# The samples' state update of a recurrent head: three products over uneven rows, or four products of 32 rows and 256 columns

### What does this kernel compute?

```
def gla_chunk(S0, q, logf, k, v):
    bcum = jnp.cumsum(logf, axis=1)
    ...
    b_end = bcum[:, -1]
    kd = k * jnp.exp(b_end[:, None] - bcum)
    S = jnp.exp(b_end)[..., None] * S0 + jnp.einsum('bshk,bshv->bhkv', kd, v)
    return S, o
```

### Which lines change?

The samples' positions are laid out so that each of the four groups of 32 rows holds two samples of its own. `by_pairs` takes positions 256 + 16 g to 287 + 16 g for group g (the groups overlap by 16), and `M2` keeps rows 16 to 31 of each group, by sample. ACT copies these columns of V and K into `V2` and `K2`, PE transposes them instead of, or beside, the plain last 80, and the state update becomes four products of 32 rows and 256 columns.

```diff
+        UPDATE = (BA[0][:, P:3 * P], BM[0][:, 0:2 * P], BM[1][:, 0:2 * P], BO[:, 0:2 * P])
...
+        def by_pairs(t):
+
+            x = t[:, 2 * P:2 * P + 4 * LS]
+            return bass.AP(x.tensor, x.offset, [list(x.ap[0]), [2 * LS, 4], [1, 4 * LS]])
...
# ScalarE
+                    if j == 6:
+                        e.wait_ge(evac, ph.group(i, 2) + 1 + BANK_CREDIT)
+                        sc.activation(V2[:].rearrange("p (g x) -> p g x", g=4), by_pairs(V), ACT.Copy).then_inc(v_paired, 1)
                     if j == 8:
...
-                        sc.activation(TV[:, 0:2, :], BO[:, 0:256].rearrange("p (a n) -> p a n", a=2), ACT.Copy)
-                        sc.activation(TV[0:80, 2, :], BO[0:80, 256:384], ACT.Copy).then_inc(tv_copied, 1)
+                        sc.activation(TV[:, 0:3, :], BO[:, 0:384].rearrange("p (a n) -> p a n", a=3), ACT.Copy)
+                        sc.activation(TV[0:80, 3, :], BO[0:80, 384:512], ACT.Copy).then_inc(tv_copied, 1)
                     if j == 9:
+                        e.wait_ge(lv_ready, i * LVR + 9)
+                        sc.activation(K2[:].rearrange("p (g x) -> p g x", g=4), by_pairs(K), ACT.Copy).then_inc(k_paired, 1)
...
             def keys_taken(i):
                 e.wait_ge(kt, i + 1)
-                sc.activation(TK[:, 0:2, :], BM[0][:, 0:256].rearrange("p (a n) -> p a n", a=2), ACT.Copy)
-                sc.activation(TK[0:80, 2, :], BM[0][0:80, 256:384], ACT.Copy).then_inc(tk_copied, 1)
+                sc.activation(TK[:], BM[0][:, 0:384].rearrange("p (a n) -> p a n", a=3), ACT.Copy).then_inc(tk_copied, 1)
...
-                    e.wait_ge(u_ready, i * 3 + 3)
+                    e.wait_ge(u_ready, i + 1)
# GpSimd
-                gp.tensor_tensor(TVM[0:80], TV[0:80, 2:3, :].to_broadcast([80, NS // 2, P]),
-                                 M4[0:80].unsqueeze(2).to_broadcast([80, NS // 2, P]), ALU.mult).then_inc(tvm, 1)
+                gp.tensor_tensor(TVM[:], TV[:, 2:3, :].to_broadcast([P, 2, P]), M2[:].unsqueeze(2).to_broadcast([P, 2, P]), ALU.mult) \
+                    .then_inc(tvm, 1)
# VectorE, chain
-                    kv, at = (BM[0], u) if u < 2 else (BM[1], u - 2) if u < 6 else (BO, u - 6)
+                    kv, at = UPDATE[u // 2], u % 2
# TensorE, level
+                if s == 0:
+                    e.wait_ge(s_done, i * NS + NS)
# TensorE, head, j == 7
-                        for k in range(3):
-                            w = min(P, T - k * P)
-                            ins = pe.transpose(BO[0:w, k * P:(k + 1) * P], V[:, k * P:k * P + w], ident[:])
-                        ins.then_inc(vt, 1)
+                        for k in range(2):
+                            pe.transpose(BO[:, k * P:(k + 1) * P], V[:, k * P:(k + 1) * P], ident[:])
+                        pe.transpose(BO[0:T - 2 * P, 3 * P:4 * P], V[:, 2 * P:T], ident[:])
+                        e.wait_ge(v_paired, n)
+                        pe.transpose(BO[:, 2 * P:3 * P], V2[:], ident[:]).then_inc(vt, 1)
# TensorE, keys_turned
-                for k in range(3):
-                    w = min(P, T - k * P)
-                    ins = pe.transpose(BM[0][0:w, k * P:(k + 1) * P], K[:, k * P:k * P + w], ident[:])
-                ins.then_inc(kt, 1)
+                for k in range(2):
+                    pe.transpose(BM[0][:, k * P:(k + 1) * P], K[:, k * P:(k + 1) * P], ident[:])
+                e.wait_ge(k_paired, i + 1)
+                pe.transpose(BM[0][:, 2 * P:3 * P], K2[:], ident[:]).then_inc(kt, 1)
# TensorE, end_of, j == 1
-                    for out, r0, rn, m0, mn in ((BM[0], 0, 32, 0, 2), (BM[1], 32, 32, 0, 4), (BO, 64, 16, 2, 2)):
-                        ins = pe.matmul(out[:, 0:mn * P], TK[r0:r0 + rn, 2, :],
-                                        TVM[r0:r0 + rn, m0:m0 + mn, :].rearrange("p m v -> p (m v)"), start=True, stop=True)
-                        ins.then_inc(u_ready, 1)
+                    for g in range(4):
+                        rowsl = slice(32 * g, 32 * g + 32)
+                        ins = pe.matmul(UPDATE[g], TK[rowsl, 2, :], TVM[rowsl].rearrange("p m v -> p (m v)"), start=True, stop=True)
+                    ins.then_inc(u_ready, 1)
```

More of the change, by code:

```diff
@@ L217, in build @@
         xin, rows = union(at_u, ("xin", [P, 3, D]), ("rows", [P, 9, P]))
-        (XA, CT, IG, AA, HH, GA, Q, FZ, V, GB, SB, K, FM, QF, W, OB, TK, TV, TVM, WR, SS, SR, FE, FT, AV, AL, EM, M4, SEL, OT, QS) = union(
+        (XA, CT, IG, AA, HH, GA, Q, FZ, V, GB, SB, K, FM, QF, W, OB, TK, TV, TVM, WR, SS, SR, FE, FT, AV, AL, EM, M2, SEL, OT, QS, K2, V2) = union(
             at_u, ("XA", [P, 363]), ("CT", [P, 363]), ("IG", [P, T]), ("AA", [P, T]), ("HH", [P, T]), ("GA", [P, T]),
             ("Q", [P, T]), ("FZ", [P, T]), ("V", [P, T]), ("GB", [P, T]), ("SB", [P, T]), ("K", [P, 3 * P]),
[L221 to L224, removed]
+            ("FM", [P, T]), ("QF", [P, T]), ("W", [P, T]), ("OB", [P, T]), ("TK", [P, 3, P]), ("TV", [P, 4, P]),
+            ("TVM", [P, 2, P]), ("WR", [P, 2, P]), ("SS", [P, NS, P]), ("SR", [P, P]), ("FE", [P, NS]),
+            ("FT", [P, 368]), ("AV", [P, 2, AVW]), ("AL", [P, T - 2 * P]), ("EM", [P, 339]), ("M2", [P, 2]), ("SEL", [P, 8 * LS]), ("OT", [P, P]),
+            ("QS", [P, 2 * P]), ("K2", [P, P]), ("V2", [P, P]))
         slot_bytes = 2 * T * 4
@@ L303, in build @@
         past_read, past_copied_out, past_q = sem("past_read"), sem("past_copied_out"), sem("past_q")
+        v_paired, k_paired = sem("v_paired"), sem("k_paired")
         u_ready, s_done, inter = sem("u_ready"), sem("s_done"), sem("inter")
@@ L1128, in _ @@
                 v.tensor_copy(SEL[:, (4 + j) * LS:(5 + j) * LS], ident[:, 24 * (j + 1):24 * (j + 1) + LS])
-            for r0, u0 in ((0, 0), (32, 2), (64, 4)):
-                own = ident[r0:r0 + 32, CH + u0 * LS:CH + (u0 + 4) * LS].rearrange("p (m w) -> p m w", w=LS)
-                ins = v.tensor_reduce(M4[r0:r0 + 32], own, mybir.AxisListType.X, ALU.add)
+            own = ident[:].rearrange("p (g m w) -> p m g w", g=4, w=LS)
+            for m in range(2):
+                ins = v.tensor_reduce(M2[:, m:m + 1], own[:, 2 + m], mybir.AxisListType.XY, ALU.add)
             ins.then_inc(masks_made, 1)
@@ L1286, in chain @@
             def chain(i):
-                e.wait_ge(u_ready, 3 * i + 3)
+                e.wait_ge(u_ready, i + 1)
                 e.wait_ge(inter, i + 2)
                 for u in range(NS):
-                    kv, at = (BM[0], u) if u < 2 else (BM[1], u - 2) if u < 6 else (BO, u - 6)
+                    kv, at = UPDATE[u // 2], u % 2
                     v.scalar_tensor_tensor(out=SS[:, u, :], in0=SS[:, u, :], scalar=FE[:, u:u + 1],
@@ L1810, in end_of @@
                     pe.matmul(BO[:, P:TP], TV[:, 1, :], AV[:, 1, 0:P + CH], start=False, stop=True)
-                    pe.matmul(BO[:, 2 * P:T], TV[0:80, 2, :], AL[0:80], start=False, stop=True, skip_group_check=True)
+                    pe.matmul(BO[:, 2 * P:T], TV[0:80, 3, :], AL[0:80], start=False, stop=True, skip_group_check=True)
                     ins = pe.matmul(BO[:, TP:T], OT[:], SEL[:], start=False, stop=True, skip_group_check=True)
```

### What did one profiled run look like?

One profiled execution on the slowest core, in us unless ns is written; L12 is line 12 of the kernel. 1 busy time (PEld: TensorE's weight loads), 2 busy tenths in 40 slices (PEclk: granted clock), 3 DMA queues, 4 the chain that ended last, 5 costly groups with the idle time before them and its releaser, 6 DMA issues.

```text
span 2721.9 us, 55557 instructions
## 1 busy us (share of the span) xinstructions
PE 2684.2 (99%) x20675; PEld 2641.5 (97%) x20675; DVE 1587.1 (58%) x2651; ACT 1178.8 (43%) x1534; POOL 452.3 (17%) x533
## 2 busy tenths in 40 slices
PE   7999999999999999999999998999999999999998
PEld 7999999999999999999999997999999999999998
DVE  7666666665554455655556657565554556455554
ACT  5554455333433343435554344544433344334444
POOL 2333343330000000070003571310000000000023
PEclk9999999999999999999999999999999999999999
DMA  6544444555545554445454531555555555555543
GB/s 173 143 136 134 138 139 128 161 152 148 145 136 144 145 144 142 134 140 145 141 143 139 153 96 46 151 146 148 147 145 153 148 148 145 149 153 150 149 137 117
DMA packets 738481, 383.04 MB, mean 141 GB/s; under 512 B 13464, under 2 KB 734660, under 8 KB 738404
## 3 DMA queue, kind: packets, MB, share of 16 engines
q1 hardware_dynamic: 723088, 367.96, 47.7%
q0 software_dynamic: 2560, 7.29, 1.1%
q10 hardware_dynamic: 12756, 6.69, 0.8%
HBM read 373.31 MB, written 8.57 MB: 140 GB/s over the span
## 4 chain that ended last, share of the span: by engine, by line
PE 96%; DVE 3%; ACT 0%; issue 0%; DMA 0%; SPq 0%; DVEq 0%; ACTq 0%
PE banks L1660 31%; PE banks L1661 30%; PE banks L1662 30%; PE banks L1726 0%; PE banks L1940 0%; DVE m L1535 0%; DVE m L1537 0%; DVE m L1536 0%; DVE wl L1085 0%; DMA xin<-in_x_sample 0%; DVE h L1141 0%; PE banks L1823 0%; PE banks L1821 0%; DVE X L1140 0%; PE banks L1731 0%
## 5 line engine op out<-in xcount | busy, mean ns | idle before, releaser
L1085 DVE TENSOR_TENSOR wl<-raw,wh 128x1024 fp32r<-128x1024 f32 x708 | 897.9, 1269 | 788.4 <-ACT wh L508 787.3
L1660 PE MATMUL banks<-h,wh 128*128 128x336 f32 (+2 forms) x3648 | 1156.3, 317 | 2.2 <-DVE wl L1136 2.2
L508 ACT ACTIVATE wh<-raw 128x1024 fp32r<-128x1024 f32 x708 | 748.9, 1058 | 919.6 <-PE banks L1662 896.6
L1661 PE MATMUL banks<-h,wh 128*128 128x336 f32 (+2 forms) x3648 | 1146.1, 314 | 0.0
L1662 PE MATMUL banks<-h,wl 128*128 128x336 f32 (+2 forms) x3648 | 1144.2, 314 | 0.0
L1660 PEld LDWEIGHTS banks<-h,wh 128*128 128x128 f32 x3648 | 685.6, 188 | 12.0 <-issue 7.9
L1661 PEld LDWEIGHTS banks<-h,wh 128*128 128x128 f32 x3648 | 685.7, 188 | 1.7
L1662 PEld LDWEIGHTS banks<-h,wl 128*128 128x128 f32 x3648 | 685.5, 188 | 0.0
L1660 PE MATMUL banks<-act,wh 128*128 128x336 f32 (+2 forms) x1872 | 588.5, 314 | 0.6 <-DVE act L1327 0.6
L1661 PE MATMUL banks<-act,wh 128*128 128x336 f32 (+2 forms) x1872 | 585.3, 313 | 0.0
L1662 PE MATMUL banks<-act,wl 128*128 128x336 f32 (+2 forms) x1872 | 584.8, 312 | 0.0
(11 more groups left out here) (387 smaller groups left out, 1651.0 us busy)
## 6 DMA issues: line engine op xcount, KB each, us to landing
raw<-in_w_up SPq DMA_DIRECT2D x172, 512.0 KB, 3.9
raw<-in_w_gate SPq DMA_DIRECT2D x172, 512.0 KB, 3.9
raw<-in_w_down SPq DMA_DIRECT2D x160, 448.0 KB, 3.6
raw<-in_w_in_e SPq DMA_DIRECT2D x96, 512.0 KB, 4.0
raw<-in_w_out_e SPq DMA_DIRECT2D x32, 512.0 KB, 3.9
raw<-in_w_down SPq DMA_DIRECT2D x32, 512.0 KB, 3.9
raw<-in_w_in_c SPq DMA_DIRECT2D x16, 512.0 KB, 3.8
raw<-in_w_glu_v SPq DMA_DIRECT2D x16, 512.0 KB, 3.9
```

What stands on the lines that cost most here:

```text
L508: sc.activation(wh[:, j % RING, :], raw[:, j % RING, :], ACT.Copy).then_inc(rounded, 1)
L1085: v.tensor_tensor(wl[:, j % RING, :], raw[:, j % RING, :], wh[:, j % RING, :].bitcast(F32), ALU.subtract) \
L1660: pe.matmul(out, whi, hi, start=first and k == 0, stop=False)
L1661: pe.matmul(out, whi, lo, start=False, stop=False)
```

### How fast was the old version?

| What | Value |
|---|---|
| median of 3 runs | 2726.42 us |
| the profiled execution | 2723.58 us |
| its span, first to last instruction | 2721.9 us |
| mean granted TensorE clock | 0.995 of full |
| PE busy | 2684.2 us, 99% of the span |
| DVE busy | 1587.1 us, 58% |
| ACT busy | 1178.8 us, 43% |
| POOL busy | 452.3 us, 17% |

### What was predicted before the run?

PE was taken to bound the kernel, its loop over heads one unbroken row of products. 10.4 + 0.1 - 1.5 = +9.0 us, added to the median 2726.4, gave 2735.4 us; range 2731.5 to 2741.5.

### Faster or slower?

The changed kernel takes 2733.82 us, the median of eight runs (2732.22 to 2735.65). The kernel before, run eight times beside it, takes 2726.45 us (2723.40 to 2727.48).

A forecast was written before the change was run, and what follows sets the result against it.

The forecast's parts named there:

- The wait, +10.4 us: Values turned: PE's fourth transpose waits for ACT's copy V2, behind output copy and two stores; 1.48 us in seven heads.
- The bounds, 1.29 to 1.80: PE's delay per head: 1.29 us if V2 starts 0.12 sooner and takes 0.21; 1.80 if 0.12 later, taking 0.48.
- the wait is shorter: ACT copies V2 while its queue issues stores: 2730.2 us, chance 0.07; or V2 ready before PE asks: 2725.8, chance 0.06.
- seven of seven: Sign against the shorter wait: ACT's next operation, its data there, started only behind the stores' issue in all seven heads.
- Head 0, +0.11: Values turned in head 0: no head before, ACT free, so only the fourth transpose's 0.11 us is added.
- The clock: Rival: PE's idle time drops the granted clock to the 1.2 GHz level, 2.5 us seven times, 2752.9 us; chance 0.03.
- The update, -1.5 us: State update: the 512-column pass goes, group 0 ends last, the fourth group hides; -0.21 us, seven times.
- the 32 in the earlier trace rows: Second layer: 32 products of 100 columns take 1.07 us, read as showing that four groups run at once.
- the rule of the Trainium skill: Products start and end in program order across row groups; the update would save nothing, the sum be 1.5 us higher.
- The eighth update: Last head's update: PE waits 0.58 us for DVE right behind it; the wait grows by what the update saves.
- Edits at nothing: Level 0's wait, K2, copies TV and TK, POOL's masked product, DVE's adds: none costs the kernel time.
- The room for K2: Keys: K2 adds 0.28 us to ACT in step 9; PE's wait for it comes a dozen tiles afterwards, without stall.

The follow-up runs named there:

- the second experiment: Changed kernel with copy V2 moved between the output's copy and the issue of the two stores; 2729.22 us, ratio 1.0011.
- group 0 later: Changed kernel with V2 copied ahead of the end of the head before, plus group 0's product issued again behind the four; 2730.33 us, one execution.
- group 1 half: Changed kernel with V2 copied ahead of the end of the head before, plus group 1's product repeated last with 128 columns; 2725.11 us, one execution.

### Why was the prediction right?

*The wait, +10.4 us: right in place, cause and size.* In the seven heads behind the first the stage is longer by 1.536, 1.477, 1.452, 1.461, 1.458, 1.459 and 1.46 us, together 10.3. The forecast was 1.48 each. Within it two pieces were off and cancel, which is luck. I counted 3 x 0.11 = 0.33 us for the three transposes, where the earlier trace rows show 0.24; and I added 0.10 for an unhidden weights' load and 0.11 for the transpose, where the dense product starts only 0.09 us after the fourth transpose (117.38 to 117.47). The copy took 0.31, not 0.28. Its start, 1.26 us after PE's first transpose by the forecast, was 1.27 in the mean of the seven heads. The 0.12 us that the upper bound adds for a wait on a register is shown by no run: V2 starts 0.11 us behind the second issue's end (116.91 to 117.02), as the rounding did before (116.36 to 116.48). The bounds, 1.29 to 1.80, were wider than needed.

*The rival "the wait is shorter" was wrong in its premise.* The engine is free beside the issue, as V2 at 115.08 in the second experiment shows, but what stands behind the issue in the program isn't started. The sign of that was in the earlier trace rows: seven of seven.

*Head 0, +0.11:* 0.109 measured.

*The clock* didn't fall: behind the waits, from 60.85 to 490.07 us of after, the granted clock is 1.00, the 2.4 GHz level. The 0.99 of the loop's window comes from its first 36.6 us, at 0.93; those are at 0.95 in the kernel before.

*The update, -1.5 us:* -0.217 in each of seven heads, -1.52. The last pass of group 0 ends it, the fourth group is free (experiment without it), and starts stay out of program order (89.40 before 89.60). One reading was off without harm: the 32 in the earlier trace rows are records, so sixteen products of two passes. By the rule of the Trainium skill weighed there ("TensorE: Matmul & The Clock Gate", Part 3, The mechanism) the update would have saved nothing; the 0.217 us speak against it once more. The eighth update saves nothing: PE's wait behind it grew from 0.58 to 0.79 us, by what the update saved.

*Edits at nothing:* level 0, K2, the copies TV and TK and POOL's product were nothing: no wait of PE names them. The room for K2 was smaller than the prediction says: in head 1 the copy ends at 127.88 and PE turns the keys at 138.13, under three tiles later and not a dozen.

*What the sum lacked: +1.05 us.* The dense products behind the update, 0.15 us in each of seven heads. The prediction took the work behind the update to be merely moved; it ran 1.3% slower. That gives back two thirds of what the update saves. With it the terms come to 10.3 + 0.1 - 1.5 + 1.05 = +9.95 us; the loop measures 432.08 - 422.25 = +9.83, and the rest is small pieces in other stretches of a head.

*From the loop to the time.* Of the 12.0 us between the two profiled executions, 9.8 are the loop; 2.9 lie in a stretch of some 205 us, from about 1249 to 1454 us of after, in the first FFN, which the change doesn't touch; -0.7 are the start-up (+0.5) and the second layer (-1.2). The row for 1260 to 1430 us (columns as in rows 2), of after and then of before:

```profile
1260.00:1430.00 170.00, 170.00 (x1095) 170.00 (x1094) 95.20 (x171) 96.01 (x103) 0.00 (x0) 1.00 0.48 139
```

```profile
1260.00:1430.00 170.00, 170.00 (x1111) 170.00 (x1110) 96.19 (x172) 97.33 (x105) 0.00 (x0) 1.00 0.51 142
```

In the same 170 us PE, busy throughout and with the clock at 1.00 in both, gets through 1095 products or through 1111. This stretch is at the slower rate in four of eleven profiled executions (after, without the fourth group, group 0 later, group 1 half) and at the faster one in the others, before among them. So one execution is no basis for a sum of a few us. The fastest runs of the two kernels differ by 2732.22 - 2723.40 = 8.8 us, the slowest by 8.2, the medians by 7.4; the forecast was 9.0 from the profiled execution, added to a median, and the 1.6 us of its miss are within the 3 to 4 us by which runs of one kernel spread. The sum was 0.8 us too small for the loop and 1.6 too large for the medians; that the second miss is no larger is in part luck.

### What carries over to other kernels?

Before a copy is added for a busy engine's sake, look at what stands ahead of it in its own engine's list: here 0.3 us of ACT work cost PE 1.47 us in each of seven heads because two DMA issues and a copy for the head before came first, and with the same copy a few lines earlier only the 0.11 us of the added transpose were left. The waiting engine's idle time in the profile gives the price; the list of the engine that it waits for gives the cure. And when an update on the bound engine gets shorter, measure through to the next fixed point behind it: a part can be given back by the products that follow.

### What did the runs show of the hardware?

- Long rows of dense products (128 rows, 336 columns) ran at one of two steady rates with the clock at 1.00: 153.3 ns (920 for six) and 155.5 ns each (933 for six). A rate can hold for long, some 205 us in the first FFN of after. In the heads it went with how the work ahead ended, the same in every head of a kernel (11.39 or 11.24 us for 72); in the first FFN it differed from one profiled execution to another, by 2.9 us in all. In both places the slower rate repeats the same six steps (of after: 151, 155, 159, 158, 153 and 157 ns, within 1 ns). What sets it is open.
- An issue of a DMA on ACT's queue (0.39 and 0.42 us) held back the next operation of the engine in the program, 0.81 us for two, while an operation ahead of it in the program ran beside it (115.08 while 115.06 was issued).
- Four groups of 32 rows run beside each other at no cost for the fourth: the update takes 0.834 us from its first 32-row pass with three and with four groups.
- The passes of different groups don't start in program order, and that bears on semaphores. After the change one increment, on the fourth group's product, tells ACT and DVE that the update is done. In head 0 that product's second pass starts at 89.734 us and group 0's second pass only at 89.932. So the increment doesn't by itself say that group 0 is through. Nothing came of it here, since DVE's first state operation of that head starts at 97.14.
